# A hybrid decoder layer on eight cores: halves in the last output tiles, and the constants moved to another DMA queue

**Trace summary.** One profiled execution on the slowest core, in us unless ns is written; L12 is line 12 of the kernel. 1 busy time (PEld: TensorE's weight loads), 2 busy tenths in 40 slices (PEclk: granted clock), 3 DMA queues, 4 the chain that ended last, 5 costly groups with the idle time before them and its releaser, 6 DMA issues.

```text
span 315.8 us, 6265 instructions; the slowest of 8 cores (311.4 to 315.8 us)
## 1 busy us (share of the span) xinstructions
PE 294.1 (93%) x1870; PEld 147.5 (47%) x1870; DVE 236.6 (75%) x414; ACT 183.9 (58%) x490; POOL 88.0 (28%) x96
## 2 busy tenths in 40 slices
PE   0399999999999979999999999999999999999991
PEld 0284444455444645644444344545444445554460
DVE  3446674979867679999966597899974837889565
ACT  3618535694774538757536668786428536464245
POOL 2995000123233315222332332113306132101050
PEclk9999899999999999999999999989999999999996
DMA  6999999999125032376998743464573311102445
GB/s 162 204 165 163 166 163 170 290 177 202 67 52 185 30 108 95 94 179 144 194 220 243 241 118 113 159 196 35 135 181 136 101 66 66 36 17 66 130 166 208
DMA packets 39873, 44.57 MB, mean 141 GB/s; under 512 B 20952, under 2 KB 29920, under 8 KB 39456
## 3 DMA queue, kind: packets, MB, share of 16 engines
q1 hardware_dynamic: 34800, 32.06, 37.9%
q0 software_dynamic: 4752, 11.77, 21.7%
q10 hardware_dynamic: 288, 0.35, 0.3%
HBM read 38.16 MB, written 10.95 MB: 156 GB/s over the span
## 4 chain that ended last, share of the span: by engine, by line
PE 90%; issue 2%; DVE 2%; DMA 2%; ACT 2%; DVEq 0%; ACTq 0%
PE ps L673 45%; PE ps L683 17%; PE ps L886 8%; PE ps L841 7%; DMA idp_sb<-idp 2%; PE ps L649 2%; PE ps L669 2%; PE ps L1083 2%; PE ps L935 1%; PE ps L797 1%; PE ps L770 1%; PE ps L772 1%; DVE hT L651 1%; PE ps L1238 1%; PE ps L897 1%
## 5 line engine op out<-in xcount | busy, mean ns | idle before, releaser
L673 PE MATMUL ps<-hT,w_in_bf 128*128 128x512 bf16 x656 | 152.6, 385 | 0.2 <-DVE X L692 0.2
L673 PEld LDWEIGHTS ps<-hT,w_in_bf 128*128 128x128 bf16 x656 | 63.7, 99 | 73.3 <-issue 11.0
L703 POOL TENSOR_TENSOR X<-X,fg_sb 128x1024 f32<-128x1024 f32 x14 | 33.9, 2420 | 83.4 <-ACT xs L603 42.9
L660 ACT ACTIVATE f<-ps 128x512 f32<-128x512 f32 (+1 forms) x34 | 19.8, 585 | 39.8 <-PE ps L673 21.4
L603 ACT ACTIVATE xs<-X 128x1024 bf16<-128x1024 f32 x29 | 30.5, 1051 | 20.4 <-DVE X L692 17.5
L683 PE MATMUL ps<-w_out_bf,mixC 128*128 128x512 bf16 (+1 forms) x136 | 35.3, 367 | 0.0
L683 PE MATMUL ps<-w_out_bf,mixG 128*128 128x512 bf16 (+1 forms) x136 | 33.2, 367 | 0.0
L692 DVE TENSOR_TENSOR X<-ps,X 128x512 f32<-128x512 f32 x28 | 19.1, 687 | 18.4 <-PE ps L683 17.8
L886 PE MATMUL ps<-w_v_bf,hT 128*128 128x512 bf16 x128 | 29.5, 379 | 0.0
L841 PE MATMUL ps<-w_in_bf,hT 128*128 128x512 bf16 x96 | 22.7, 379 | 0.0
L661 ACT ACTIVATE f<-f 128x512 f32<-128x512 f32 (+1 forms) x34 | 20.9, 618 | 1.7
(11 more groups left out here) (196 smaller groups left out, 456.2 us busy)
## 6 DMA issues: line engine op xcount, KB each, us to landing
X<-x_all SPq DMA_DIRECT2D x23, 512.0 KB, 5.6
y<-X SPq DMA_DIRECT2D x14, 512.0 KB, 2.9
w_in_bf<-w_in_l POOLq DMA_DIRECT2D x24, 256.0 KB, 21.3
w_out_bf<-w_out_l POOLq DMA_DIRECT2D x2, 1024.0 KB, 51.1
X<-gla_in SPq DMA_DIRECT2D x8, 256.0 KB, 4.7
gla_s<-X SPq DMA_DIRECT2D x8, 256.0 KB, 4.5
w_v_bf<-w_v_l POOLq DMA_DIRECT2D x1, 1024.0 KB, 23.0
X<-x_all POOLq DMA_DIRECT2D x2, 512.0 KB, 37.6
```

The lines of the kernel that those rows point to most:

```text
L660: op("act", lambda e: e.activation(out=f.t[:, 0:W], in_=bank.t[:, 0:W], func=AF.Exp, scale=-1.0), dur, [bank.r], [f.r], key, fill)
L673: op("pe", lambda e: [e.matmul(out=bank.t[:], lhsT=w_in_bf[:, c, kc, :], rhs=hT.t[:, kc, :], start=(kc == 0), stop=(kc == KC - 1)) for kc ...
L703: op("pool", lambda e: e.tensor_tensor(out=xb.t[:], in0=xb.t[:], in1=fgb.t[:], op=ALU.mult), 2.4, [xb.r, fgb.r], [xb.r], key + 2, fill)
```

**Starting point.**

- median of 3 runs: 315.29 us
- the profiled execution: time, span of its slowest core: 317.33 us, 315.8 us
- spans of the eight cores: 311.4 to 315.8 us
- TensorE matmul busy: 294.1 us (93%)
- VectorE, ScalarE, GpSimd busy: 236.6, 183.9, 88.0 us
- chain that ended last: PE 90%, issue 2%, DVE 2%, DMA 2%, ACT 2%
- last matmul ends, span ends: 308.7 us, 315.8 us

**Task.**

```python
def mixer_layer(x, S0, conv0, norm_gain, w_in, w_gk_up, b_gk, gla_norm_gain, conv_w, w_out):
    h = rmsnorm(x, norm_gain)
    proj = jnp.einsum('bld,dn->bln', h, w_in)
    q, k, v, g_gla, gk_lr, u, b_gate, c_gate, g_conv = jnp.split(proj, SPLIT_IDX, axis=-1)
    ...   # gated linear attention, per-head RMSNorm, SiLU gate -> o
    ...   # short gated convolution over 3 tokens, SiLU gate -> yc
    mix = jnp.concatenate([o, yc], axis=-1)
    out = x + jnp.einsum('blm,md->bld', mix, w_out)
...
y_prompt = rmsnorm(hp, final_norm_gain)
```

**Change tried.** At the start the constants are issued on SyncE's queue, keyed between the first and the second x tile, and the assumed landing times and the assumed begin of the DMA are new. At the end the last but one tile is added, squared and scaled by halves of 512 columns, with two stores; the tile before it is scaled in one operation on VectorE; the last tile is worked in one half and two quarters, with the first half's gain on GpSimd. For the last item's tiles two and three the split of the matmul group before the last eighth is dropped (for tile one in its second half). The sample's masked copies get a longer assumed duration and an earliest time.

```diff
-    DMA_BEGIN = 12.0
+    DMA_BEGIN = 10.0
...
-            dma("act", lambda e: e.dma_start(out=idp.t[:], in_=idp_d), idp.slot, [], [idf.r, prm.r], -1, 84 * KB, land=7.0)
+            dma("sp", lambda e: e.dma_start(out=idp.t[:], in_=idp_d), idp.slot, [], [idf.r, prm.r], 0.05, 84 * KB, land=5.5)
...
-                        [], [B_wlr.r], key, 128 * KB, cost=0.65, land=5.6)
+                        [], [B_wlr.r], key, 128 * KB, cost=0.65, land=8.0)
...
-                             land=(7.4, 9.0, 11.5, 13.5)[r0 // 128] if ...
+                             land=(5.2, 7.2, 9.2, 11.2)[r0 // 128] if ...
...
-        def out_tile(lhs, parts, m_res, rows, r0, key, fill=False, xb=None, port_free=False, lead=14):
+        def out_tile(lhs, parts, m_res, rows, r0, key, fill=False, xb=None, port_free=False, lead=14, whole=False):
             xb = xb or x_load(r0, key - lead, key - lead)
+            if port_free:
+                sums = one("sums", [128, 5], F32, 5)
+                junk2 = XS.new(2)
+
+            def half_done(hf, bank):
+                cs = slice(hf * 512, (hf + 1) * 512)
+                op("dve", ... tensor_tensor(out=xb.t[:, cs], in0=bank.t[:], in1=xb.t[:, cs], op=ALU.add), 0.69, ...
+                op("act", ... activation(out=junk2.t[:, cs], in_=xb.t[:, cs], func=AF.Square, accum_out=sums.t[:, hf:hf + 1]), 0.77, ...
+                if hf == 0:
+                    op("act", ... sums 2 = Identity(sums 0 / D + EPS)
+                    return
+                op("act", ... sums 3 = Ln(sums 1 / D + sums 2)
+                op("act", ... sums 4 = Exp(-0.5 * sums 3)
+                for q in range(2):
+                    qs = slice(q * 512, (q + 1) * 512)
+                    op("dve", ... scalar_tensor_tensor(out=xb.t[:, qs], in0=xb.t[:, qs], scalar=sums.t[:, 4:5], in1=fgb.t[:, qs], ...), 0.75, ...
+                    dma("sp", ... dma_start(out=y_d[r0:r0 + rows, qs], in_=xb.t[0:rows, qs]), ...
             for hf in range(2):
                 bank = PS.new()
-                out_mm(bank, slice(0, 512), hf, lhs, parts, m_res, key + hf, fill)
+                out_mm(bank, slice(0, 512), hf, lhs, parts[hf], m_res, key + hf, fill)
+                if port_free:
+                    half_done(hf, bank)
+                    continue
...
-            if port_free:
+            if whole:
                 op("dve", lambda e: e.scalar_tensor_tensor(out=xb.t[:], in0=xb.t[:], scalar=st.t[:, 2:3], in1=fgb.t[:], op0=ALU.mult, op1=ALU.mult),
...
         def out_tile_last(lhs, parts, m_res, r0, key, xb):
-            Q = [slice(q * 256, (q + 1) * 256) for q in range(4)]
-            for q in range(4):
+            W = [slice(0, 512), slice(512, 1024)]
+            Q = [slice(0, 512), slice(512, 768), slice(768, 1024)]
+            for q in range(3):
...   # per piece: matmuls, add on VectorE, square on ScalarE
-                if q < 2:
-                    op("dve", ... pf = xb * fgb, 0.4
+                if q == 0:
+                    op("pool", ... pf = xb * fgb (512 columns), 1.25
...   # Identity sums after pieces 0 and 1, then Ln, Exp
+            op("act", ... xb[:, 0:512] = pf * acc 6, 0.72
+            op("dve", ... xb[:, 512:1024] = xb * acc 6 * fgb, 0.75
...
+                if last and t:
+                    parts = [parts if t == 1 else [(0, 8, [b.r for b in mc])], [(0, 8, [b.r for b in mc])]]
+                else:
+                    parts = [parts, parts]
...
-                                                                   op0=ALU.mult) for s in range(4)], 1.0, [vts.r, prm.r], [vm.r], kg, True)
+                                                                   op0=ALU.mult) for s in range(4)], 1.6, [vts.r, prm.r], [vm.r], kg, True, kg - 14.0)
```

More of the change, by code:

```diff
@@ L597, in x_load @@
             x_ops.append(dma("pool" if early else "sp", lambda e: e.dma_start(out=xb.t[:], in_=x_all[r0:r0 + 128, :]), _Late(xb), [], [xb.r], key, 600 * KB,
-                             land=(7.4, 9.0, 11.5, 13.5)[r0 // 128] if r0 < 512 and key < 1 else None, rel=0.0 if early else rel, cost=0.65 if early else 0.5, after=x_ops[0:1] if early else ()))
+                             land=(5.2, 7.2, 9.2, 11.2)[r0 // 128] if r0 < 512 and key < 1 else None, rel=0.0 if early else rel, cost=0.65 if early else 0.5, after=x_ops[0:1] if early else ()))
             return xb
@@ L685, in out_mm @@
                 op("pe", mm, 0.163 + (hi - lo) * (n / 2400.0 + 0.0025), m_res + res + [B_wout[hf].r], [bank.r], key, fill)
-        def out_tile(lhs, parts, m_res, rows, r0, key, fill=False, xb=None, port_free=False, lead=14):
+        def out_tile(lhs, parts, m_res, rows, r0, key, fill=False, xb=None, port_free=False, lead=14, whole=False):
             xb = xb or x_load(r0, key - lead, key - lead)
+            if port_free:
[3 more added lines that the diff above has]
+                cs = slice(hf * 512, (hf + 1) * 512)
+                op("dve", lambda e: e.tensor_tensor(out=xb.t[:, cs], in0=bank.t[:], in1=xb.t[:, cs], op=ALU.add), 0.69,
+                   [bank.r, xb.R[hf]], [xb.R[hf]], key + hf)
+                op("act", lambda e: e.activation(out=junk2.t[:, cs], in_=xb.t[:, cs], func=AF.Square, accum_out=sums.t[:, hf:hf + 1]), 0.77,
+                   [xb.R[hf]], [junk2.R[hf], sums.R[hf]], key + hf)
+                if hf == 0:
+                    op("act", lambda e: e.activation(out=sums.t[:, 2:3], in_=sums.t[:, 0:1], func=AF.Identity, scale=1.0 / D, bias=EPS),
+                       0.25, [sums.R[0]], [sums.R[2]], key)
+                    return
+                op("act", lambda e: e.activation(out=sums.t[:, 3:4], in_=sums.t[:, 1:2], func=AF.Ln, scale=1.0 / D, bias=sums.t[:, 2:3]), 0.25,
+                   [sums.R[1], sums.R[2]], [sums.R[3]], key + 1)
+                op("act", lambda e: e.activation(out=sums.t[:, 4:5], in_=sums.t[:, 3:4], func=AF.Exp, scale=-0.5), 0.2,
+                   [sums.R[3]], [sums.R[4]], key + 1)
+                for q in range(2):
+                    qs = slice(q * 512, (q + 1) * 512)
+                    op("dve", lambda e, qs=qs: e.scalar_tensor_tensor(out=xb.t[:, qs], in0=xb.t[:, qs], scalar=sums.t[:, 4:5], in1=fgb.t[:, qs],
+                                                                      op0=ALU.mult, op1=ALU.mult), 0.75, [xb.R[q], sums.R[4], fgb.r], [xb.R[q]], key + 2)
+                    dma("sp", lambda e, qs=qs: e.dma_start(out=y_d[r0:r0 + rows, qs], in_=xb.t[0:rows, qs]), _Slot(None, "yt2_%d" % q), [xb.R[q]], [],
+                        key + 3, rows * 2 * KB, out=True)
@@ L694, in out_tile @@
                    [bank.r, xb.r], [xb.r], key + hf, fill)
+            if port_free:
+                return
             junk = XS.new()
             st = rms_stat(xb, junk, key + 2, fill)
-            if port_free:
+            if whole:
                 op("dve", lambda e: e.scalar_tensor_tensor(out=xb.t[:], in0=xb.t[:], scalar=st.t[:, 2:3], in1=fgb.t[:], op0=ALU.mult, op1=ALU.mult),
                    1.28, [xb.r, st.r, fgb.r], [xb.r], key + 3)
-                dma("sp", lambda e: e.dma_start(out=y_d[r0:r0 + rows, :], in_=xb.t[0:rows, :]), _Slot(None, "yt2"), [xb.r], [], key + 4,
-                    rows * 4 * KB, out=True)
+                dma("sp", lambda e: e.dma_start(out=y_d[r0:r0 + rows, :], in_=xb.t[0:rows, :]), _Late(xb), [xb.r], [], key + 4, rows * 4 * KB, out=True)
                 return
@@ L713, in out_tile_last @@
         def out_tile_last(lhs, parts, m_res, r0, key, xb):
-            junk = XS.new(4)
-            acc = one("acc", [128, 9], F32, 9)
-            pf = FT.new(2)
-            Q = [slice(q * 256, (q + 1) * 256) for q in range(4)]
-            for q in range(4):
-                bank = PS.new()
[L721 to L725, removed]
-                if q < 2:
[L727 to L744, removed]
+            junk = XS.new(3)
@@ new lines, in out_tile_last @@
+            acc = one("acc", [128, 7], F32, 7)
+            pf = FT.new()
+            W = [slice(0, 512), slice(512, 1024)]
+            Q = [slice(0, 512), slice(512, 768), slice(768, 1024)]
+            for q in range(3):
+                bank = PS.new()
+                n = Q[q].stop - Q[q].start
+                out_mm(bank, slice(0, 512) if q == 0 else slice(q * 256 - 256, q * 256), 1 if q else 0, lhs, parts[1], m_res, key + 0.1 * q, False)
+                op("dve", lambda e, bank=bank, q=q, n=n: e.tensor_tensor(out=xb.t[:, Q[q]], in0=bank.t[:, 0:n], in1=xb.t[:, Q[q]], op=ALU.add),
+                   0.42 if q else 0.69, [bank.r, xb.R[q]], [xb.R[q]], key + 0.1 * q)
+                op("act", lambda e, q=q: e.activation(out=junk.t[:, Q[q]], in_=xb.t[:, Q[q]], func=AF.Square, accum_out=acc.t[:, q:q + 1]),
+                   0.59 if q else 0.77, [xb.R[q]], [junk.R[q], acc.R[q]], key + 0.1 * q)
+                if q == 0:
+                    op("pool", lambda e: e.tensor_tensor(out=pf.t[:, W[0]], in0=xb.t[:, W[0]], in1=fgb.t[:, W[0]], op=ALU.mult),
+                       1.25, [xb.R[0], fgb.r], [pf.r], key)
```

(21 more changed lines are left out.)

**Forecast.** The prediction took TensorE to bound the whole span, with gains only at the ends: 315.29 us less 0.9 (tail) less 0.3 (start) gives 314.1 us, between 312.2 and 316.2; faster 0.54, within 0.3% 0.24, slower 0.22.

**After the run.** The kernel needs nearly the same time, 0.27% less.

The changed kernel takes 314.42 us (median of 20 runs) against 315.31 us for the kernel before (20 runs): a ratio of 0.9973 with a 95% interval of 0.9960 to 0.9985, 0.85 us less. The profiled execution of after took 313.71 us with a span of 312.1 us on its slowest core, core 5.

What follows compares the result with a forecast made beforehand.

Steps and rivals of the forecast that it cites:

- the change acts at its two ends: Whole span: TensorE sets the time, matmuls being 90% of the chain; the change acts only where TensorE waits or has finished.
- I take 0.9 us off the tail: After the last matmul: ScalarE's remaining work takes some 3.6 us instead of 4.55; the last store, about 3 us, stays.
- at most 0.3 us, because the third x tile waits for its own load: Kernel start: first square some 0.3 us sooner without constants ahead; third tile's load keeps the same bytes ahead, limiting the gain.
- The way to the other side: Queues of all engines reorder, sooner-released weights delay the third x tile, TensorE waits over 2 us more: 316.5 us; slower 0.22.

**Why the prediction came out as it did.**

The predicted 314.1 us and the measured 314.42 us lie close, but the sum behind the number was not what happened: the nearness is luck.

**The main cause, which had no term.** The prediction said that the change acts at its two ends, and took the two new numbers of the sample's masked copies (an assumed duration of 1.6 instead of 1.0, and an earliest time) only as something that might reorder queues for the worse. They were the gain, and it lies between the two ends. With these two numbers alone changed (and plain copies in place of the transposing DMAs, which by themselves left the time at a ratio of 1.0004) the kernel took 312.61 us, 0.9901 of before. Before, twelve copies (6.1 us of VectorE) ran ahead of the sample's keys, and TensorE waited 1.7 us for these keys on every core; behind that wait the granted clock of some cores fell to 0.50 for 3.4 us, by an estimate another 1.7 us, and the slowest core, which sets the time, was nearly always such a one. With the numbers changed neither the wait nor the fall is there, and the stretch between the first wide projection and the last matmul is 3.3 us shorter on the median core. In the full change it is 2.8 us shorter than with plain copies alone.

**The tail: "I take 0.9 us off the tail".** This is the step that failed. A shorter tail is what the code gives by itself, if less than forecast: with the tail alone changed it went from 7.11 to 6.62 us and the kernel took 315.10 us, a ratio of 0.9975. But in the full change the tail is 8.36 us, 1.25 us longer than before. It was costed on the order of the old trace, and that order did not hold. The x loads of the last item's output tiles keep a fixed time in the scheduler's plan, while the new start and the new numbers of the copies make the plan before them shorter: tile 1's load is issued 10.2 us before the last matmul ends instead of 13.2 us. The plan then adds the first half of tile 2 before tile 1, tile 1's scaling comes at the very end in front of the last tile's, and on two of eight cores VectorE waits for the load as well. Releasing these loads 4 us earlier in the otherwise full change (with plain copies in place of the transposing DMAs) brought the old order, a tail of 6.26 us, and 312.35 us (0.9926 of before). So 1.5 to 2.1 us of the gain were given back by the fixed release; this is shown by that run. Either part alone takes only 1.5 us off the 13.2 us, and with either alone the order held.

**The start: at most 0.3 us, because the third x tile waits for its own load.** The bound held, the reason did not. The first square moved from 7.02 to 5.35 us, but with the constants ahead of it the second x tile's load landed later: its square moved from 8.64 to 10.12 us, behind a wait of 3.03 us, and the third followed at 11.77 us (11.78 before) with no wait for its own load. With the start alone changed the kernel took 315.63 us, a ratio of 1.0007, so the 0.3 us in the sum were too much.

**The way to the other side, a reordering by the new numbers.** Reordering did cost time, but in the tail and not at the third x tile. The changed start and the masked copies together, with the old tail, took 315.29 us: nothing was left of the 3.1 us that the copies bring alone, 1.4 us of it by a longer tail on the median core, the rest not explained. On the median core the prediction had 2.8 us too little gain before the last matmul and some 2.2 us too much behind it (0.9 us off the tail instead of 1.25 us on); the two errors nearly cancelled.

**What to carry to other kernels.**

Where a list scheduler fixes all queues from assumed durations, a changed number is a change of the program: cost each of them by the wait that it moves, here 1.7 us of TensorE behind 6.1 us of copies and the lower clock behind that wait, before costing the code that looks larger. A release at an absolute planned time is a hidden bound: as soon as the work before it gets shorter it must move too, or part of the gain can be given back, here at the end. And a sum whose terms are all read from the old order holds only as long as that order does.

**What the runs showed of the hardware that was not expected.**

The same masked copy of 128x512 on VectorE took 0.34 us as a rule and up to 2.46 us. In the trace of after, core 6, one of four was long just where GpSimd ran a product of 2.44 us:

```profile
113.12 3.24 DVE L1269 TENSOR_SCALAR X<-vts,idp_sb 128x512 bf16<-128x512 bf16 x4
```
```profile
113.77 2.44 POOL L732 TENSOR_TENSOR X<-X,fg_sb 128x1024 f32<-128x1024 f32 x1 [7.92 <-ACT xs L603]
```

The Trainium skill, in "SBUF — State Buffer", section "SBUF: two separate sides", says that VectorE in some modes and GpSimd take a shared pair of ports for a whole instruction and that the other is blocked. The trace agrees in size (2.46 beside 2.44 us), and no single assumed duration fits copies that take 0.34 us or 2.46 us; no run took GpSimd's product away, so the cause of the long copy is not shown.

A wait of 1.7 us in TensorE's work was followed on some cores by 3.4 us at the lower clock (0.50 granted, 110.86 to 114.27 us on one core of the kernel with plain copies), so on these cores the wait cost about twice its length.

The start of the first wide projection differs by up to 3.7 us between the eight cores of one execution with the same program (20.45 to 24.14 us with the masked copies alone changed). The time is that of the slowest core, so a gain at the start read from one core means little.
